# A diagonal product moved behind the next head's scores, and a key stage whose first token group is reordered

**Profile.** How to read it: one execution, slowest core, us unless ns; L and a number is a source line. 1 busy time by engine, 2 the same in 40 slices (tenths; PEclk the granted TensorE clock), 3 DMA queues, 4 the chain that set the end, 5 groups by cost and what they waited for, 6 DMA issues and landing times. The chain is left out here.

```text
span 919.7 us, 13506 instructions; the slowest of 8 cores (907.0 to 919.7 us)
## 1 busy us (share of the span) xinstructions
PE 742.2 (81%) x4082; PEld 635.0 (69%) x4082; DVE 529.6 (58%) x810; ACT 394.1 (43%) x660; POOL 315.3 (34%) x214
## 2 busy tenths in 40 slices
PE   0478499999999997674687767888694999999992
PEld 0466378888887885574566555777673899999992
DVE  4954684776577464444599984666456262123326
ACT  3443143225225134343576644555533454445540
POOL 0534123014014015321496641222277473334420
PEclk9999799999999999787799989999886888889997
DMA  8945777469358376746898528340296445545601
GB/s 267 314 144 138 212 258 231 138 212 285 113 195 277 115 235 197 274 168 244 270 286 279 184 92 275 112 164 1 97 290 207 138 155 166 176 150 179 184 1 46
DMA packets 89367, 171.75 MB, mean 187 GB/s; under 512 B 4112, under 2 KB 55216, under 8 KB 86128
## 3 DMA queue, kind: packets, MB, share of 16 engines
q1 hardware_dynamic: 89296, 170.88, 58.2%
HBM read 129.71 MB, written 41.16 MB: 186 GB/s over the span
## 5 line engine op out<-in xcount | busy, mean ns | idle before, releaser
L1706 POOL TENSOR_TENSOR f_up_l<-f_up_raw,f_up_h 128x2048 fp32r<-128x2048 f32 x16 | 74.4, 4652 | 97.5 <-ACT f_up_h L1660 97.5
L1782 DVE TENSOR_TENSOR f_a_l<-f_act,f_a_h 128x256 fp32r<-128x256 f32 x32 | 25.7, 805 | 97.7 <-ACT f_a_h L1694 97.7
L105 PE MATMUL f_ps_u<-r_wk,f_up_h 128*128 128x256 f32 x256 | 76.1, 297 | 0.0
L107 PE MATMUL f_ps_u<-r_wk,f_up_h 128*128 128x256 f32 x256 | 76.1, 297 | 0.0
L106 PE MATMUL f_ps_u<-r_wk,f_up_l 128*128 128x256 f32 x256 | 76.1, 297 | 0.0
L1745 DVE TENSOR_TENSOR f_down_l<-r_down_raw,f_down_h 128x2048 fp32r<-128x2048 f32 x18 | 44.5, 2474 | 39.3 <-ACT f_down_h L1665 39.3
L105 PE MATMUL a_ps<-a_h_h,a_wk_h 128*128 128x512 f32 (+1 forms) x160 | 60.4, 378 | 6.4 <-POOL r_hq L710 4.1
L710 POOL TENSOR_TENSOR r_hq<-a_h_f,a_h_h 128x512 fp32r<-128x512 f32 (+1 forms) x32 | 36.4, 1149 | 78.2 <-ACT a_h_h L606 78.2
L710 POOL TENSOR_TENSOR k_lat_l<-a_h_f,k_lat_h 128x512 fp32r<-128x512 f32 (+1 forms) x11 | 12.2, 1135 | 143.8 <-ACT k_lat_h L606 143.8
L105 PE MATMUL a_ps<-k_wv_h,a_h_h 128*128 128x512 f32 (+1 forms) x144 | 57.4, 399 | 4.5 <-POOL k_wv_l L706 4.5
L106 PE MATMUL a_ps<-a_h_h,a_wk_l 128*128 128x512 f32 (+1 forms) x160 | 60.1, 376 | 0.0
(11 more groups left out here) (291 smaller groups left out, 2154.7 us busy)
## 6 DMA issues: line engine op xcount, KB each, us to landing
a_raw<-ada_later SPq DMA_DIRECT2D x32, 512.0 KB, 4.8
k_scratch<-k_keys SPq DMA_DIRECT2D x32, 512.0 KB, 3.9
v_scratch<-k_vals SPq DMA_DIRECT2D x32, 512.0 KB, 4.3
l_vpair<-v_scratch SPq DMA_DIRECT2D x8, 2048.0 KB, 10.7
f_up_raw<-w_up SPq DMA_DIRECT2D x16, 1024.0 KB, 6.4
r_down_raw<-w_down SPq DMA_DIRECT2D x16, 1024.0 KB, 5.0
a_x<-x SPq DMA_DIRECT2D x16, 512.0 KB, 8.0
b_ada<-ada_first SPq DMA_DIRECT2D x8, 1024.0 KB, 16.0
```

The source lines that it names most:

```text
L105: pe.matmul(out, wh, xh, start=first, stop=False)
L107: return pe.matmul(out, wh, xl, start=False, stop=last)
L1706: nc.gpsimd.tensor_tensor(up_l[:, i % SLOTS, :, :], up_raw[:, i % SLOTS, :, :], up_h[:, i % SLOTS, :, :].bitcast(F32), ALU.subtract).then_ ...
L1782: nc.vector.tensor_tensor(a_l[:, f % 3, :], act2[:, f % 2, :], a_h[:, f % 3, :].bitcast(F32), ALU.subtract).then_inc(al_made, 1)
```

**Old kernel.**

| | before |
|---|---|
| time, median of 3 (lowest to highest) | 917.47 us (917.28 to 927.96) |
| the profiled execution: time, span of the slowest core | 921.27 us, 919.7 us |
| spans of the 8 cores | 907.0 to 919.7 us |
| busy in the span: TensorE, VectorE, ScalarE, GpSimd | 742.2, 529.6, 394.1, 315.3 us |
| mean DMA rate | 187 GB/s |

**Reference program.**

```python
x = layer_norm(x, ln_in_g, ln_in_b)
mod = silu(c) @ w_ada + b_ada          # six rows of 1024: shift, scale, gate, twice
shift1, scale1, gate1, shift2, scale2, gate2 = split(mod, 6)
h = x * (1 + scale1) + shift1
sb_q, sb_k, sb_v, c_q, c_kv, k_rope = split(h @ w_in)
kv = rms_norm(c_kv, kv_norm_g) @ w_ukv # keys and values of the 8 latent heads
# 8 stick-breaking heads, then 8 latent heads:
p = softmax(where(allowed, (q_nope @ k_nope + q_rot @ k_rot) * MLA_QK_DIM ** -0.5, min))
mla_out = p @ v
x = layer_norm(ALPHA * x + (1 + gate1) * (concat(sb_out, mla_out) @ w_o), ln1_g, ln1_b)
ff = square(relu((x * (1 + scale2) + shift2) @ w_up)) @ w_down
out = layer_norm(ALPHA * x + (1 + gate2) * ff, ln2_g, ln2_b)
```

**Change tried.** In the latent attention the two matmuls that spread the diagonal leave the end of head k-1's round and stand in the next round, behind the next head's scores of its first three blocks; ScalarE's copy into `shares` moves to the front of the next round. In the key stage's token group 0 only weight pieces 4 and 5 are loaded ahead; pieces 6 to 9 each follow the store of a key pair, and the first two pieces of `ada_later` follow the stores of values. ScalarE splits piece 4 to 7 ahead of one key job each, and pieces 8 and 9 behind the first two value jobs. Tables say how many weighted sums each job of each group makes: 3, 10, 11 and 8 in the four groups, where it was 8 in each.

```diff
--- before.py
+++ after.py
@@ -426,6 +426,18 @@
                 return columns[:, :, 3 * SBW + (i - OWN_C) * P:3 * SBW + (i - OWN_C + 1) * P]
             return T["w_uq"][(i - OWN_U) * P:(i - OWN_U + 1) * P, :]
 
+        def modulations(g, j):
+
+            keys_at = ((0, 0, 0, 0), (1, 2, 1, 2), (1, 2, 2, 2), (2, 2, 2, 2))
+            values_at = ((0, 0, 1, 2), (1, 0, 1, 2), (1, 0, 1, 2), (0, 0, 0, 0))
+            if SBK <= j < SBV:
+                return keys_at[g][j - SBK]
+            return values_at[g][j - SBV] if SBV <= j < LATE else 0
+
+        def modulated(g, j):
+
+            return sum(modulations(a, b) for a in range(g + 1) for b in range(JOBS) if (a, b) < (g, j))
+
         def late(j):
 
             return (j - LATE) // 2
@@ -533,15 +545,17 @@
                     source = T["x"][((g + 1) * 4 + t) * P:((g + 1) * 4 + t + 1) * P, :] if g + 1 < NG else T["x_own"][t * P:(t + 1) * P, :]
                     sp.dma_start(x[:, t, :], source).then_inc(x_loaded[t], 16)
                 if g == 0:
-                    for n in range(2 * SLOTS, FIRST + SLOTS):
+                    for n in range(4, 6):
                         piece(n)
                 if g == NG - 1:
                     sp.dma_start(table_own[:, :, :], T["rope_own"]).then_inc(own_loaded, 16)
-                ahead = FIRST + SLOTS + g * KD
+                ahead = FIRST + SLOTS
                 last = g == NG - 1
                 for k in range(4):
                     store_keys(g, SBK + k)
-                    for n in range(2 * k, 2 * k + 2) if last else (k,):
+                    if g == 0:
+                        piece(6 + k)
+                    for n in range(modulated(g, SBK + k), modulated(g, SBK + k + 1)):
                         piece(ahead + n)
                 if g + 1 < NG:
                     load_table(g + 1)
@@ -550,11 +564,16 @@
                         sp.wait_ge(turn_read, turn(g, TURNS))
                         sp.dma_start(W["rot"][:, g * TG:(g + 1) * TG], rot[:, :].bitcast(F32)).then_inc(rot_stored, 16)
                     store_values(g, SBV + k)
-                    piece(ahead + (KD if last else 4) + k)
+                    if g == 0 and k < SLOTS:
+                        piece(FIRST + k)
+                    for n in range(modulated(g, SBV + k), modulated(g, SBV + k + 1)):
+                        piece(ahead + n)
+                    if last:
+                        piece(ahead + ADA + k)
                 for k in range(8):
                     (store_keys if makes_keys(LATE + k) else store_values)(g, LATE + k)
-                    if last and ahead + KD + 4 + k < EARLY:
-                        piece(ahead + KD + 4 + k)
+                    if last and ahead + ADA + 4 + k < EARLY:
+                        piece(ahead + ADA + 4 + k)
             for t in range(OT):
 
                 sp.wait_ge(xhat_made, 4 * (NG - 1) + t + 1)
@@ -651,15 +670,14 @@
             for g in range(NG):
                 for t in range(4):
                     squares(g, LAT + t, t, KV_RANK)
-                    if g == 0:
+                    if g == 0 and t < 2:
                         weight_high(2 + t)
                 act.wait_ge(lvar_made, g + 1)
                 nc.scalar.activation(lroot[:, :], lvar[:, :], ACT.Sqrt).then_inc(lroot_made, 1)
                 for j in range(SBK, SBV):
+                    if g == 0:
+                        weight_high(4 + j - SBK)
                     key_high(g, j)
-                    if g == 0 and j < SBK + 2:
-                        weight_high(6 + 2 * (j - SBK))
-                        weight_high(7 + 2 * (j - SBK))
                 act.wait_ge(var_made, g + 1)
                 nc.scalar.activation(root[:, :], var[:, :], ACT.Sqrt).then_inc(root_made, 1)
                 for j in range(SBV, LATE):
@@ -667,6 +685,8 @@
                         slice_high(g, KD)
                         slice_high(g, KD + 1)
                     value_high(g, j)
+                    if g == 0 and j < SBV + 2:
+                        weight_high(8 + j - SBV)
                     if j == SBV + 1:
                         rotary_high(g)
                     if g == NG - 1:
@@ -794,12 +814,13 @@
                     out = nc.vector.scalar_tensor_tensor(out=to[rows, half, OWN:2 * OWN], in0=ps[rows, j % BANKS, 0:OWN], scalar=scale, in1=high, op0=ALU.mult, op1=ALU.subtract)
                 out.then_inc(job_low, 1)
 
-            def modulate(g, k):
-
-                n = FIRST + g * KD + k
+            def modulate(n):
+
+                m, k = divmod(n, KD)
+                n += FIRST
                 dve.wait_ge(raw_loaded[n % SLOTS], 16 * (n // SLOTS + 1))
                 weights = raw[:, n % SLOTS, :]
-                nc.vector.scalar_tensor_tensor(out=weights, in0=weights, scalar=1.0, in1=A["c_row"][:, :], op0=ALU.mult, op1=ALU.mult, accum_out=R["mod"][:, 2 + g, k:k + 1]).then_inc(ada_used, 1)
+                nc.vector.scalar_tensor_tensor(out=weights, in0=weights, scalar=1.0, in1=A["c_row"][:, :], op0=ALU.mult, op1=ALU.mult, accum_out=R["mod"][:, 2 + m, k:k + 1]).then_inc(ada_used, 1)
 
             def weight_low(i):
                 dve.wait_ge(w_high, i + 1)
@@ -820,8 +841,8 @@
                 normalise_latents(g)
                 for j in range(SBK, SBV):
                     key_low(g, j)
-                    for k in (j - SBK,) if g < NG - 1 else range(2 * (j - SBK), 2 * (j - SBK) + 2):
-                        modulate(g, k)
+                    for n in range(modulated(g, j), modulated(g, j + 1)):
+                        modulate(n)
                     t = j - SBK
                     if t < tiles:
                         dve.wait_ge(x_loaded[t], 16 * (g + 1))
@@ -837,12 +858,12 @@
                         rotary_low(g)
                         dve.wait_ge(root_made, g + 1)
                         refine_rsqrt(nc, own, rstd[:, :], var[:, :], root[:, :], tmp[:, :])
-                    if g < NG - 1:
-                        modulate(g, 4 + j - SBV)
                     if SBV < j < SBV + 3:
                         for t in (2 * (j - SBV) - 2, 2 * (j - SBV) - 1):
                             if t < tiles:
                                 nc.vector.tensor_scalar(x[:, t, :], x[:, t, :], moments[:, t, 0:1], rstd[:, t:t + 1], ALU.subtract, ALU.mult).then_inc(xhat_made, 1)
+                    for n in range(modulated(g, j), modulated(g, j + 1)):
+                        modulate(n)
                 for j in range(LATE, JOBS):
                     slice_read(g + 1, j - LATE)
                     (key_low if makes_keys(j) else value_low)(g, j)
@@ -1368,6 +1389,9 @@
 
             for k in range(HEADS + 2):
                 if made(k - 2):
+                    act.wait_ge(turned, (k - 2) * TURNS + INV + 1)
+                    at_least(act, y_made, k - 3)
+                    nc.scalar.activation(shares[rows_of(k - 2), :, :], ps_t[0:HD, INV % 2, 0:2, :], ACT.Copy).then_inc(shares_made, 1)
                     act.wait_ge(pv_done, (k - 1) * UNITS)
                     at_least(act, y_sum_made, k - 2)
                     nc.scalar.activation(y_low[:, :, :, :], ps_y[HD:P, :, :, :], ACT.Copy).then_inc(y_low_made, 1)
@@ -1385,10 +1409,6 @@
                     high(k - 1, X)
                 if made(k):
                     exponential(k, w_b[:, k % 2, :], ps_s[:, B, :], 2, b_bias, b_exp)
-                if made(k - 1):
-                    act.wait_ge(turned, (k - 1) * TURNS + INV + 1)
-                    at_least(act, y_made, k - 2)
-                    nc.scalar.activation(shares[rows_of(k - 1), :, :], ps_t[0:HD, INV % 2, 0:2, :], ACT.Copy).then_inc(shares_made, 1)
 
         @block.gpsimd
         def _(pool):
@@ -1524,6 +1544,11 @@
                         mm = product(ps_s[:, j, :], k, P, P, j, True)
                     mm.then_inc(a_done, 1)
                 if made(k - 2):
+                    pe.wait_ge(diagonal_made, k - 1)
+                    slot_free(k - 2, INV)
+                    for tile in range(2):
+                        mm = pe.matmul(ps_t[0:HD, INV % 2, tile, :], R["ones"][:, 0:HD], diagonal[:, tile, :], start=True, stop=True)
+                    mm.then_inc(turned, 1)
                     values(k - 2, B)
                     values(k - 2, X)
                 if made(k - 1):
@@ -1544,11 +1569,6 @@
                     values(k - 1, A1)
                     turn(k - 1, X)
                     values(k - 1, A2)
-                    pe.wait_ge(diagonal_made, k)
-                    slot_free(k - 1, INV)
-                    for tile in range(2):
-                        mm = pe.matmul(ps_t[0:HD, INV % 2, tile, :], R["ones"][:, 0:HD], diagonal[:, tile, :], start=True, stop=True)
-                    mm.then_inc(turned, 1)
 
 
 def output_rows(T, i):
```

**Estimate beforehand.** TensorE was taken to bound the kernel in both places: 917.5 - 13 (key stage's group 0) - 9 (latent attention) = 895.5 us, plus a little for new waits, giving 897 us, range 888 to 908.

**Effect.** Run time went down by 0.89%.

Over 22 runs of each, the kernel before took 918.82 us (median) and the changed one 912.15 us; the ratio is 0.9911 (95% interval 0.9889 to 0.9933), which is 8.2 us on 918.8. The forecast was 897 us.

The account below looks back on a forecast made before the run.

Parts of the forecast that it names:

- latent term: Latent attention: six of eight TensorE waits for the diagonal, about 1.5 us each, go behind the next scores: 9 us.
- key-stage term: Token group 0: 13.4 us of waiting goes, minus 1.5, plus 1 to 2 us: 13 us off TensorE's path.
- long wait in group 0: Token group 0: TensorE's 13.4 us wait for VectorE's reads of turned latents should go, with stores ahead of pieces.
- the shorter wait may grow by 1 to 2 us: Token group 0: TensorE's 4.5 us wait for split value weights stays and may grow, since pieces 6 and 7 follow stores.
- new waits by moved sums: Sums moved to groups 1 and 2, late third-sum piece in group 0: a little taken off, 895.5 to 897 us.
- A term without a row: Token group 0: 1 to 2 us gained from a TensorE that no longer idles there.
- The way to a slower kernel: Two sums per job in groups 1 and 2 delay stores and VectorE, 2 us in some sixteen jobs: 930 us; chance 0.05.

**Why the prediction was wrong.**

The forecast was 897 us, from two terms: 13 us out of the key stage's first token group, and 9 us out of the latent attention. The kernel went from 918.82 to 912.15 us. The latent term was right but for 2 us of size; the key-stage term did not come, and its mechanism was right only for the first of its waits.

**The main cause.** The whole gain is the moved diagonal product: alone it brings 907.84 us, ratio 0.9894. The key stage's reordering alone takes 919.71 us, ratio 1.0039, so it gains nothing and costs a little. What it frees in group 0 it loses to a later wait for the value weights and to the sums that it moved to groups 1 and 2.

**Right: the latent term.** TensorE's waits for the diagonal fell from 11.8 us in eight heads to 1.7 us in one, and the stage from 108.7 to 97.6 us. The forecast left two heads waiting, about 3 us; the two waits that can stay measured 1.7 us and at most 0.5, so some 10 us of waiting went where 9 were counted. What took the stage's last 1 us was not traced.

**Right: the long wait in group 0 goes.** The forecast saw the long wait start at the first key store, issued behind all weight pieces. On core 6 that store was issued at 80.29 us instead of 96.63, and TensorE's wait of 12.0 to 14.8 us for the turned latents is gone on every core.

**The step that failed: "the shorter wait may grow by 1 to 2 us".** TensorE's wait for the split value weights grew by 8 us, from a median of 2.4 to 10.3 us over the cores. The forecast saw that the last two pieces of these weights would follow stores, and priced that at 1 to 2 us in all. The runs show two delays, each larger. The queue issues in program order, so a piece waits until the keys of the store ahead of it are made, though its slot is free: counted from the first key product, the last piece was issued at 21.7 us instead of 16.8 (medians over the cores), 3.1 us of that with its slot already free. And it lands later behind the store's 512 KB: ScalarE had it 7.0 us after its issue instead of 4.2. With these two pieces issued ahead of the stores again, the first of them was in ScalarE's hands 4.2 us after its issue, the wait fell to 2.9 to 6.6 us and group 0 from 93.6 to 88.7 us; the kernel took 906.82 us (907.84 with the diagonal product alone). The Trainium skill, "DMA: Bandwidth & Descriptors", section "Queues, rings and completion order", says that on each DMA engine the descriptors of a ring are consumed in ring order; these times of 4.2 us ahead of the stores and 7.0 us behind one agree.

**The step that was sized too small: new waits by moved sums.** About 1.5 us were taken off for them (895.5 to 897). Group 0 now makes three weighted sums at its end. The piece of the third lands late, and TensorE waits 2.1 to 3.9 us (median 2.7, before 0.4) for VectorE's read of a turned slice behind it, a wait that was foreseen and had no price of its own. Groups 1 and 2 grew from 74.8 us each to 76.6 and 77.5. With the same ten sums in group 1, but one per value job instead of two in the last, that group took 75.1 us: the second sum had stood right ahead of VectorE's read of the next group's first slice, and its load ahead of a store. In group 2 most of the loss stayed with that edit (76.8 us): ScalarE waits there for stores that land late, and whether the number of sums or the key jobs that make two hold them up is open. The kernel with both repairs, the pieces ahead and one sum per value job, was not run.

The sum for group 0, from medians over the cores: 13.3 us of waiting gone, 8.0 us more for the weights, 2.3 us more for the third sum, which leaves 3.0 us; measured were 2.9. Against these, groups 1 and 2 gave back 4.5.

**A term without a row.** The forecast added 1 to 2 us for a TensorE that no longer idles in group 0. No run shows this gain: the three waits account for the 2.9 us alone. So the key stage was to give 11.5 us (13 less the 1.5 taken off) and lost 1.6; of the gap of 13.1 us the weights' wait makes some 6.5, the moved sums 5.3 and this term 1.5.

**The way to a slower kernel** that the forecast named, sums in groups 1 and 2 that hold up the queue's stores and VectorE, did happen, at 1.8 and 2.7 us per group instead of the 2 us in each of some sixteen jobs that it was priced at.

**What to carry to other kernels.**

When a load is moved behind a store in one queue, price two things: the time until the store's data are made, which now delays the load's issue (3.1 us here with its slot free), and the store's transfer, which delays its landing (2.8 us here). Ask then what waits for that load next: the wait of 13.3 us removed at one point of this chain came back as 8.0 us at the next point that the same queue feeds. Work moved off a stalled stretch into a full one isn't free where it stands right ahead of a read that the busy engine waits for: one sum more between two reads cost 1.4 us of VectorE and 1.3 us of TensorE (core 6). Measure the parts of a double change apart, since one of them may be carrying the other.

**What the runs showed of the hardware.**

Two 512 KB loads were in ScalarE's hands 4.6 and 4.2 us after their issue (medians over eight cores) with no store right ahead of them in the queue, and 6.8 and 7.0 us after it when each stood right behind a 512 KB store. With both back ahead of the stores the first took 4.2 us; the second was split later, since ScalarE first stood 2.4 to 4.0 us for a store to free a key buffer. The releaser that the profile names may be wrong where two producers end close together, 0.22 us on core 6: on seven of eight cores it named VectorE for a wait that only GpSimd's result could end.
